# The first three strips of a float32 transformer block on one core: value strip first with the gate columns beside its weights, other PSUM banks for its second half

**Profiler page.** One profiled execution on the slowest core, in us unless ns is written; L12 is line 12 of the kernel. 1 busy time (PEld: TensorE's weight loads), 2 busy tenths in 40 slices (PEclk: granted clock), 3 DMA queues, 4 the chain that ended last, 5 costly groups with the idle time before them and its releaser, 6 DMA issues.

```text
span 1408.8 us, 18109 instructions
## 1 busy us (share of the span) xinstructions
PE 1374.4 (98%) x6833; PEld 1162.9 (83%) x6833; DVE 943.4 (67%) x1660; ACT 492.4 (35%) x868; POOL 209.0 (15%) x228
## 2 busy tenths in 40 slices
PE   7999999999998999999999999999999998999997
PEld 6988888889888878888877888888888887888887
DVE  5838458458377863554577976677787778877775
ACT  6323213313335453222334533343444434222222
POOL 5001201202303000000005000000000004444441
PEclk9999999999999999999999999999999999999999
DMA  5111201200313220010132132244444449799603
GB/s 181 41 50 31 60 31 31 60 30 31 105 61 107 74 88 32 30 60 7 54 120 105 46 113 98 75 165 159 140 142 164 145 168 366 263 305 316 237 30 120
DMA packets 109255, 156.44 MB, mean 111 GB/s; under 512 B 6448, under 2 KB 67952, under 8 KB 109168
## 3 DMA queue, kind: packets, MB, share of 16 engines
q1 hardware_dynamic: 109168, 155.28, 32.5%
HBM read 112.79 MB, written 42.47 MB: 110 GB/s over the span
## 4 chain that ended last, share of the span: by engine, by line
PE 64%; DVE 3%; issue 1%; ACT 0%; POOLq 0%; POOL 0%; ACTq 0%; DVEq 0%
PE PS L2185 9%; PE PS L2183 9%; PE PS L2184 9%; PE PS L1866 7%; PE PS L1867 6%; PE PS L1868 6%; PE PS L2213 4%; PE PS L2215 4%; PE PS L2214 4%; PE PS L2069 2%; DVE SG L1416 1%; PE PS L2079 0%; DVE xT L1500 0%; PE PS L2247 0%; DVE QK L1449 0%
## 5 line engine op out<-in xcount | busy, mean ns | idle before, releaser
L1866 PE MATMUL PS<-XH,WH 128*128 128x512 f32 (+1 forms) x448 | 174.8, 390 | 3.4 <-issue 3.3
L1868 PE MATMUL PS<-XH,WL 128*128 128x512 f32 (+1 forms) x448 | 168.5, 376 | 0.0
L1867 PE MATMUL PS<-XL,WH 128*128 128x512 f32 (+1 forms) x448 | 168.5, 376 | 0.0
L1500 DVE TENSOR_TENSOR xT<-PS,xT 128x512 f32<-128x512 f32 x128 | 87.6, 688 | 46.9 <-PE PS L1868 46.4
L1708 DVE TENSOR_TENSOR xT<-PS,xT 128x512 f32<-128x512 f32 x120 | 80.8, 688 | 43.2 <-PE PS L2215 42.9
L1866 PE MATMUL PS<-YH,WH 128*128 128x512 f32 x256 | 101.7, 397 | 0.7 <-issue 0.7
L1866 PEld LDWEIGHTS PS<-XH,WH 128*128 128x128 f32 x448 | 84.7, 189 | 19.5 <-issue 4.4
L1868 PE MATMUL PS<-YH,WL 128*128 128x512 f32 x256 | 99.8, 390 | 0.0
L1867 PE MATMUL PS<-YL,WH 128*128 128x512 f32 x256 | 99.7, 390 | 0.0
L1868 PEld LDWEIGHTS PS<-XH,WL 128*128 128x128 f32 x448 | 84.7, 189 | 15.8
L1867 PEld LDWEIGHTS PS<-XL,WH 128*128 128x128 f32 x448 | 84.7, 189 | 14.6
(11 more groups left out here) (386 smaller groups left out, 3467.8 us busy)
## 6 DMA issues: line engine op xcount, KB each, us to landing
forms_hi<-HS SPq DMA_DIRECT2D x56, 256.0 KB, 2.4
raw<-in_f_w_up_dram SPq DMA_DIRECT2D x11, 1024.0 KB, 5.8
rawE<-in_f_w_gate_dram SPq DMA_DIRECT2D x10, 1024.0 KB, 5.7
raw<-in_f_w_down_dram SPq DMA_DIRECT2D x40, 256.0 KB, 3.8
raw<-in_a_w_in_dram SPq DMA_DIRECT2D x8, 1024.0 KB, 5.2
forms_lo<-U SPq DMA_DIRECT2D x32, 256.0 KB, 2.6
XH<-forms_hi SPq DMA_DIRECT2D x16, 512.0 KB, 6.4
XL<-forms_lo SPq DMA_DIRECT2D x12, 512.0 KB, 7.0
```

The source lines that it names most:

```text
L1500: v.tensor_tensor(xt, PS[:, g % NB, :], xt, ALU.add).then_inc(s_fd, 1)
L1866: mm(dst, wh, xh, start=(k == 0), stop=False)
L1867: mm(dst, wh, xl, start=False, stop=False)
L1868: last = mm(dst, wl, xh, start=False, stop=(k == len(tiles) - 1))
```

**Old kernel.**

- time, median of 3 runs: 1410.9 us (1410.3 to 1411.56)
- profiled execution, time: 1410.57 us
- its span: 1408.8 us
- PE busy: 1374.4 us, 98% of the span
- PEld busy: 1162.9 us, 83%
- DVE busy: 943.4 us, 67%
- ACT busy: 492.4 us, 35%
- POOL busy: 209.0 us, 15%
- chain of waits: PE 64%, DVE 3%, issue 1%

**Computes.**

```python
def rmsnorm(x, g):
    xf = x.astype(F32)
    xf = xf * lax.rsqrt(jnp.mean(xf * xf, axis=-1, keepdims=True) + EPS)
    return (xf * g.astype(F32)).astype(x.dtype)

def mlstm_mix(xn, w_in, conv_w, gate_b, norm_g, w_out):      # 4 heads, dk 128, dv 256
    proj = xn @ w_in
    qk, v, o, g = jnp.split(proj, [2 * H * dk, 2 * H * dk + H * dv, 2 * H * dk + 2 * H * dv], axis=-1)
    qk = jax.nn.silu(causal_dwconv(qk, conv_w)).astype(F32)   # 4 taps
    g = g.astype(F32) + gate_b.astype(F32)
    i_pre = g[..., :H]
    log_f = jax.nn.log_sigmoid(g[..., H:])
    ...
    def step(carry, inp):                                     # over chunks
        C, n, m = carry
        b = jnp.cumsum(fc, axis=-1)
        dmat = b[..., :, None] - b[..., None, :] + ic[..., None, :]
        ...
        m_t = jnp.maximum(inter, jnp.max(dmat, axis=-1))
        w_intra = jnp.exp(dmat - m_t[..., None])
        ...
    h = head_rmsnorm(from_chunks(h), norm_g) * jax.nn.sigmoid(o.astype(F32))
    return h.astype(xn.dtype) @ w_out

def reference(...):                                           # depth 1, x [1, 1024, 1024] float32
    memn = rmsnorm(mem, norm_mem)
    h = x
    h = h + mlstm_mix(rmsnorm(h, norm_mix[0]), a_w_in[0], a_conv_w[0], a_gate_b[0], a_norm[0], a_w_out[0])
    h = h + cross_attn(rmsnorm(h, norm_x[0]), memn, x_w_q[0], x_w_kv[0], x_w_o[0])
    h = h + swiglu(rmsnorm(h, norm_ffn[0]), f_w_gate[0], f_w_up[0], f_w_down[0])
    return rmsnorm(h, norm_final)
```

**Patch.** The order of the first strips becomes value, query-key, output gate. The 16 gate columns, 8 high and 8 low parts, are stored beside each 256 high columns of the value strip (`GW`), so the value products give the gate values too, with tokens on the partitions: of three products for a token tile and k, one has 272 columns, one 264 and one 256. The separate gate products, the copy of their rows and their transposes are gone, and so is one of six gate steps.

The value strip now has one PSUM bank for each token tile: 0 to 3 in its first half, 4, 5, 6 and again 3 in its second. ACT copies the results of the first half out between the roundings of the second half's pieces. The four late x tiles have SBUF places of their own, their loads wait for the first four loads alone, and ACT copies both halves of each (before, DVE copied one of them). The value strip is loaded and rounded in two halves; POOL makes the low part of the first, DVE that of the second. DVE makes all low parts of the 16 pieces (before, half of them were POOL's). The gate steps stand at query-key group 3 and at output-gate groups 0 to 3.

```diff
-    STRIPS = [("qk", 0), ("v", 0), ("o", 0)]
+    STRIPS = [("v", 0), ("qk", 0), ("o", 0)]
...
+    GATED = AT["v", 0]
+    assert GATED == 0
+    ngroups = lambda n: TT if n == GATED else NGROUPS[STRIPS[n][0]]
+    GROUPS = [(n, r) for n in range(len(STRIPS)) for r in range(ngroups(n))]
...
+    bank_at = lambda n, r: (0, 1, 2, 3, 4, 5, 6, 3)[r] if n == GATED else GI[n, r] % NB
+    FIRST_OUT = (3, 0, 1, 2)
...
-    for step, (kind, r) in enumerate([("v", 0), ("v", 2), ("v", 3), ("o", 0), ("o", 1), ("o", 3)]):
-        part(kind, 0, r, ("gates", step, None))
+    part("qk", 0, 3, ("gates", 0, None))
+    for step in range(1, 5):
+        part("o", 0, step - 1, ("gates", step, None))
...
-        who = "dve" if c in (2, 3) or (c < 2 and k % 2 == 0) or (c == 5 and k >= KT // 2) else "pool"
+        who = "dve" if c in (2, 3) or c < 2 or (c == 5 and k >= KT // 2) else "pool"
         los[who] += 1
         LO[c, k] = (who, los[who])
-    BC = [3, 5, 4, 5, 4, 5]
-    X_BANK = [0, 4, 6, 0, 4, 6, 4, 6]
-    X_BEFORE = [None, None, None, 0, 1, 2, 4, 5]
+    BC = [4, 7, 4, 5, 4, 5]
...
+        GW = sb_at("GW", [P, KT, SW + 2 * GCOLS], late_at, F32R)
+        zg = sb_at("zg", [P, TT, 2 * GCOLS], late_at + 8704)
...
+            for t in range(4):
+                sp.dma_start(xin[t], x_t[t]).then_inc(s_xin[t], 16)
+            for v, at, n in ((norm_x, NORM_X, KT), (norm_ffn, NORM_F, KT), (a_norm, A_NORM, KT), (norm_mix, NORM_M, KT)):
+                sp.dma_start(vrows[at:at + n, :], v[0].rearrange("(k p) -> k p", p=P)).then_inc(s_vec, 16)
+            sp.dma_start(vrows[CONV:CONV + TAPS * KT, :],
+                         a_conv_w[0].rearrange("j (k p) -> (j k) p", p=P)).then_inc(s_vec, 16)
+            dst, src = strip_src("v", 0)[0]
+            sp.dma_start(dst[:, 0:KT // 2], src[:, 0:KT // 2]).then_inc(s_w0, 16)
+            sp.dma_start(wg_raw, cols(a_w_in, G0, 2 * H)).then_inc(s_wg, 16)
+            for t in range(4):
+                sp.wait_ge(s_xin[t], 16)
+                sp.dma_start(xlate[t], x_t[4 + t]).then_inc(s_xin[t], 16)
+                if t == 1:
+                    sp.dma_start(dst[:, KT // 2:], src[:, KT // 2:]).then_inc(s_wdma, 16)
+            sp.dma_start(gbias[:, :], a_gate_b[0:1, :].to_broadcast([P, 2 * H])).then_inc(s_gb, 16)
+            sp.wait_ge(s_wl0, 1)
...
-            def split_lo_half(n, u):
-
-                pool.wait_ge(s_whi, n + 1)
+            def split_first_half():
+
+                pool.wait_ge(s_w0h, 1)
                 for q in range(2):
-                    at = slice((2 * u + q) * HALF, (2 * u + q + 1) * HALF)
-                    last = gp.tensor_tensor(WL[:, n % 2, at], raw_of(n)[:, at], WH[:, n % 2, at].bitcast(F32), ALU.subtract)
-                if u:
-                    last.then_inc(s_wlo, 1)
-                else:
-                    last.then_inc(s_wl0, 1)
+                    k = slice(2 * q, 2 * q + 2)
+                    at = slice(q * HALF, (q + 1) * HALF)
+                    last = gp.tensor_tensor(WL[:, 0, at].rearrange("p (k n) -> p k n", k=2),
+                                            raw[:, at].rearrange("p (k n) -> p k n", k=2),
+                                            GW[:, k, 0:SW].bitcast(F32), ALU.subtract)
+                last.then_inc(s_wl0, 1)
...
+                    if n == GATED:
+                        sc.activation(VV[:, 0, r, 0:DV], bank[:, 0:DV], ACT.Copy)
+                        sc.activation(zg[:, r, :], bank[:, DV:DV + 2 * GCOLS], ACT.Copy).then_inc(s_fa, 1)
...
+            def late_tile(t):
 
                 act.wait_ge(s_turn, t + 1)
-                dst, src = tile_of(t, 0, 4)
-                sc.activation(dst, src, ACT.Copy).then_inc(s_xta, 1)
-
-            square_x(0)
-            square_x(1)
-            square_x(2)
-            square_x(3)
-            split_hi(0)
+                for unit in range(2):
+                    dst, src = tile_of(t, unit)
+                    sc.activation(dst, src, ACT.Copy).then_inc(s_xta, 1)
+
+            def split_first(u):
+
+                k = slice(u * KT // 2, (u + 1) * KT // 2)
+                src = raw[:, u * KT * P:(u + 1) * KT * P].rearrange("p (k n) -> p k n", k=KT // 2)
+                if u == 0:
+                    act.wait_ge(s_w0, 16)
+                    sc.activation(GW[:, k, 0:SW], src, ACT.Copy).then_inc(s_w0h, 1)
+                else:
+                    act.wait_ge(s_wdma, 16)
+                    sc.activation(GW[:, k, 0:SW], src, ACT.Copy).then_inc(s_whi, 1)
+
+            for t in range(4):
+                square_x(t)
+            split_first(0)
             for k in range(KT):
                 pieces(0, (k,))
-                if k in (1, 3, 4, 5):
-                    square_x({1: 4, 3: 5, 4: 6, 5: 7}[k])
-                if k in (1, 3, 4, 5):
-                    half_tile({1: 4, 3: 5, 4: 6, 5: 7}[k])
-            pieces(1, range(KT))
+                if k == 0:
+                    split_first(1)
+                if 1 <= k <= 4:
+                    late_tile(k + 3)
+                if 2 <= k <= 5:
+                    square_x(k + 2)
+
+            def split_second(u):
+
+                if u == 0:
+                    act.wait_ge(s_wdma, 16 * DMAS[1][1])
+                at = slice(u * KT * P, (u + 1) * KT * P)
+                last = sc.activation(WH[:, 1, at], raw[:, at], ACT.Copy)
+                if u:
+                    last.then_inc(s_whi, 1)
+
+            for k in range(KT):
+                pieces(1, (k,))
+                if 1 <= k <= 4:
+                    evac(GATED, FIRST_OUT[k - 1])
+                if 4 <= k <= 5:
+                    split_second(k - 4)
...
-                    dve.wait_ge(s_gpe, 1)
-                    v.tensor_copy(grow.rearrange("p (a s) -> p a s", a=NHALF), PS[0:4 * H, NB:NB + 2, :]).then_inc(s_gr, 1)
-                if step == 1:
-                    dve.wait_ge(s_gpe, 2)
                     dve.wait_ge(s_gb, 16)
-
-                    z = X2[:, 0:TT * 4 * H].rearrange("p (c g) -> p g c", g=4 * H)
+                    dve.wait_ge(s_fa, FREED[used(GATED) - 1][1])
+
+                    z = zg[:, :, :].rearrange("p c g -> p g c")
...
+            for t in range(4):
                 dve.wait_ge(s_turn, t + 1)
-                dst, src = tile_of(t, k0, KT)
+                dst, src = tile_of(t, 0)
                 v.tensor_copy(dst, src).then_inc(s_xt, 1)
-
-            for t in range(4):
-                out_of_psum(t, 0)
             dve.wait_ge(s_vturn, 1)
-            v.tensor_copy(vcols[:, :], PS[:, 2, 0:NVEC]).then_inc(s_vc, 1)
-            dve.wait_ge(s_vc, 1)
-            for k in range(KT):
-                pieces(0, (k,))
-                if k in (1, 3, 4, 5):
-                    out_of_psum({1: 4, 3: 5, 4: 6, 5: 7}[k], 4)
+            link(v.tensor_copy(vcols[:, :], PS[:, 0, 0:NVEC]))
+            pieces(0, (0,))
+            pieces(0, (1,))
+            dve.wait_ge(s_wg, 16)
+            link(v.tensor_copy(GW[:, :, SW:SW + GCOLS], wg_raw))
+            v.tensor_tensor(GW[:, :, SW + GCOLS:], wg_raw, GW[:, :, SW:SW + GCOLS].bitcast(F32), ALU.subtract).then_inc(s_wgs, 1)
+            pieces(0, (2, 3))
+            dve.wait_ge(s_whi, 1)
+            second = slice(KT * P, 2 * KT * P)
+            by_k = lambda t: t.rearrange("p (k n) -> p k n", k=KT // 2)
+            v.tensor_tensor(by_k(WL[:, 0, second]), by_k(raw[:, second]), GW[:, KT // 2:, 0:SW].bitcast(F32),
+                            ALU.subtract).then_inc(s_wlo, 1)
+            pieces(0, range(4, KT))
...
+                        elif n == GATED:
+                            last.then_inc(s_wl0, 1)
...
+                    if second is not None and k == len(tiles) // 2:
+                        wait_strip(second)
...
+            def first_value(half, between=None):
+
+                wide, narrow = SW + 2 * GCOLS, SW + GCOLS
+                for kk in range(KT):
+                    if between is not None:
+                        between(kk)
+                    lo_ready(pe, half, kk)
+                    for r in range(half * NT, half * NT + NT):
+                        if kk == 0 and r == NT:
+                            pe.wait_ge(s_xnf, PAT[0, KT - 1] + 1)
+                            pe.wait_ge(s_xta, 2 * NT)
+                        if kk == 0 and r == TT - 1:
+                            pe.wait_ge(s_fa, FREED[GI[GATED, 0]][1])
+                        bank = PS[:, bank_at(GATED, r), :]
+                        xh, xl = xpart(kk, r * P, P)
+                        mm(bank[:, 0:wide], xh, GW[:, kk, 0:wide], start=(kk == 0), stop=False, skip_group_check=True)
+                        mm(bank[:, 0:narrow], xl, GW[:, kk, 0:narrow], start=False, stop=False, skip_group_check=True)
+                        last = mm(bank[:, 0:SW], xh, col(GATED, kk, 0, SW)[1], start=False, stop=(kk == KT - 1),
+                                  skip_group_check=True)
+                        if kk == KT - 1:
+                            last.then_inc(s_mm, 1)
```

(156 more changed lines are left out.)

20 lines of the change are left out of this document (6 added, 14 removed).

**After the run.** New time over old: 0.9985, so close to no change.

| | before | changed |
|---|---|---|
| time, median | 1411.37 us (15 runs) | 1408.61 us (15 runs) |
| ratio | | 0.9985, 95% interval 0.9978 to 0.9992 |
| profiled span | 1408.8 us | 1406.4 us |
| PE busy | 1374.4 us | 1369.4 us |
| POOL busy | 209.0 us | 194.8 us |

The kernel became 0.15% faster, 2.1 us by the ratio, in the range of the forecast and at half its size. The outcome it favoured, faster by over 0.2%, did not come, though the interval (0.08% to 0.22%) just reaches it.

The account below looks back on a forecast made before the run. TensorE, nearly always busy in the prologue, was taken to bound it: -7.0 + 1.4 + 2.3 = -3.3 us, with a first product 1 us earlier -4.4 us, so 1406.5 us, range 1402.8 to 1410.2.

Parts of the forecast that it names:

- The removed gate products: Prologue, TensorE's queue: the 32 separate gate products of 512 columns go, which takes out 7.26 us.
- The wait for the gate chain: After TensorE's last query-key group: 5.45 us of products cover only part of the 7.7 us to the chain's end, about 2.3 us idle.
- the second half 1 us later: First strip: ScalarE, already 92% busy, gets more work, so the second half starts about 1 us behind 32.80 us.
- 1 us won by an earlier first product: Kernel start: only half a strip and one late tile stand ahead, so the first product may start 1 us earlier.
- Waits for banks in the second half: First strip's second half: waits for banks cost 0.4 us.
- the sum had 7.0: Prologue, TensorE: gate products and small transposes removed, gate columns added to the value products, together -7.0 us.
- The columns added in the first half: Value products: part of the 1,536 gate columns added over both halves, put at 0.7 us in all.
- the gate steps' share: TensorE's gate steps: the eight small transposes of the gate rows go, an estimated 0.4 us saved.
- The rival of the forecast: First strip: ScalarE and DVE pace both halves, some 0.6 us for each of 16 pieces; about 1415 us, slower had 0.09.

**Why the prediction was half right.**

The forecast was 1406.5 us, 4.4 us less than before, with 0.72 on a gain of over 0.2%. The measured 1408.61 us lies in its range, but the gain is 0.15% (ratio 0.9985, 0.9978 to 0.9992), 2.1 us. The main cause of so small an outcome: the change takes 7.3 us of products out of TensorE's queue, but puts the gate chain (DVE's and ScalarE's steps from the gate values to the log of the forget gate) behind DVE's third convolution, and TensorE waits for it. With nothing moved but that chain's first step, three query-key groups earlier, into DVE's 6.56 us of idle time, the kernel took 1403.09 us (ratio 0.9954, 0.9942 to 0.9966). The stretch from the start of the first strip's second half to the end of the third strip, called the stretch below, fell by 4.3 us.

- *The removed gate products, 7.26 us.* Right. With the chain early and 32 unread products put back in their place, the stretch grew by 7.31 us, from 57.12 to 64.43, and the time went back to 1411.33 us (ratio 0.9996, 0.9987 to 1.0006).
- *The wait for the gate chain, 2.3 us.* Right in mechanism and near in size: the profile has TensorE idle for 2.39 us, and the stretch with the wait at full clock was 59.8 us, against 57.12 with the chain early and no wait, 2.7 us.
- *What the idle time does to the clock.* Left out, and the term that failed. Behind the 2.39 us nine products took 3.70 us in place of 2.04 (up to 0.43 us each in place of 0.227), at a granted clock of 0.50, which is 1.2 in place of 2.4 GHz. It cost 1.6 us: the stretch took 61.44 us, and 59.81 with ten unread products in the wait. It happened in two profiles of the changed kernel and not in one of a kernel with shorter squares, whose wait was also 2.39 us and whose stretch took 59.80 us. The Trainium skill, TensorE: Matmul & The Clock Gate, Part 1, says that the gate knows two levels, and that the same kernel shows another number of slow products at its start from run to run. The traces agree with both: stretches are at 0.50 or 1.00, and the window from 15 to 20 us has 1.00 in one profile of the changed kernel and 0.66 in the other.
- *The first half: the second half 1 us later, and 1 us won by an earlier first product.* The net, nothing, was nearly right in one profile (the second half started at 33.04 us, 0.24 later than before) and 1 us short in the other (33.85, with a stretch at the half clock on the first products, which the kernel before had there too: 0.68 between 15 and 20 us). The credit was no credit: the first product came 2.2 us earlier, and all of it vanished before the second half, since ScalarE sets the pace. With the squares of the late tiles taken from an eighth of their columns, which leaves out most of that work, the second half started at 31.61 us, 1.1 to 1.4 us earlier than in two profiles with the full squares. An early start is worth something only if what paces the rest also starts early.
- *Waits for banks in the second half, 0.4 us.* None. It took 11.78 us for 96 products of 256 to 272 columns. At the value strip's own pace before, 0.12 us for 256 columns, and 0.34 us for the added columns, that is 11.86.
- *What wasn't counted.* With the chain early, the stretch from the second half to the end of the third strip was 8.5 us shorter than before (57.12 against 65.65), where the sum had 7.0. Half a value strip (96 starts 0.12 us apart, 11.5 us) is longer than half a query-key strip (48 at 0.227, 10.9), and the change swaps one for the other in the first half, where it lies under ScalarE's pace: 0.6 us. The columns added in the first half lie there too, so 0.34 us of them count and not 0.7. What is left, 8.53 - 7.26 - 0.6 + 0.34 = 1.0 us, is by subtraction the gate steps' share, put at 0.4; it was not measured by itself, and with the halves as they were measured, 11.05 us before and 11.78 after, it is 0.7.

So the prologue as profiled gained 3.97 us, close to the 4.4 foretold, by errors that cancel: 1.6 us of clock that the sum didn't have, against 0.4 us of waits that never came and about 1.5 us of gain that wasn't counted. In a second profile of the changed kernel it gained 3.16. Of the 3.97 us the first profile lost 1.3 again at 503 us, where TensorE idles 2.06 us in both kernels and the clock fell behind it only in the changed one. In the second profile it didn't, and 2.9 us were left at the end, a span of 1405.9 us. While TensorE still has work, the kernel before shows three stretches at the half clock, the changed kernel four in each profile.

How often the clock falls behind the new wait over the runs stays open. The mean granted clock was 0.9936 for the changed kernel (15 runs), but for the kernel before it was 0.9948 in one series of 13 runs and 0.9938 in another, so these means don't tell the two kernels apart. In the first of these series it was 0.9954 (5 runs) with the chain early and 0.9972 (5 runs) with ten unread products in the wait.

The rival of the forecast, that ScalarE and DVE pace both halves and eat the gain, holds in part, for the first half alone: TensorE idled 0.76 us and 0.77 us there for DVE's low parts, at two pieces and not at each. The second ran without a wait, 11.78 us.

**What to carry to other kernels.**

When work is taken out of the queue of the bounding engine, work out again for each chain that used to finish under it when it now becomes ready; here 7.3 us gone turned a chain that was never waited for into 2.4 us of idle time. Put such a chain where its engine idles, in program order, not where it is needed: one line moved tripled the gain, from 0.15 to 0.46%. Count an idle time of TensorE of 2 us or more at its own length and, as an estimate from these traces, with some probability 1.3 to 1.6 us more for the clock behind it.

**What the runs showed of the hardware.**

- An idle time of 2.06 to 2.40 us in a TensorE that is otherwise busy was followed by a granted clock of 0.50 in some executions and of 1.00 in others: the 2.39 us at the gate chain were followed by 0.50 in both profiles of the changed kernel and by 1.00 in that of the kernel with shorter squares, and the 2.06 us near 504 us by 0.50 in one profile of the changed kernel and by 1.00 in the other. Starts of products of 512 columns lie 0.43 us apart at 0.50 and 0.227 at 1.00.
- Ten products without a reader, 2.43 us of them, made the kernel faster than it is without them (ratio to before 0.9963, 0.9951 to 0.9975, against 0.9985, 0.9978 to 0.9992).
- Between the exponential and the logarithm inside the chain ScalarE has a table load of 1.28 us (`ACT_TABLE_LOAD`), and another of 1.28 us behind the logarithm. The Trainium skill, ScalarE: Activation LUTs, What ACT_TABLE_LOAD costs, has 1283 ns for the load itself, and the trace agrees. The first of them is two fifths of the chain's 3.1 us.
